# Moving side-chain steps earlier in a single-core sequence-model kernel

### Which function is being tuned?

```python
# mLSTM: projections, gates from all of q, k, v
q = einsum('bshi,hij->bshj', xmc_h, w_q)
k = einsum('bshi,hij->bshj', xmc_h, w_k) * (MLSTM_DQK ** -0.5)
v = einsum('bshi,hij->bshj', xm_h, w_v)
o = sigmoid(einsum('bshi,hij->bshj', xm_h, w_o))
gates = concatenate([q, k, v], axis=-1) @ w_if + b_if
ig, lf = gates[..., :4], log_sigmoid(gates[..., 4:])
h = mlstm_chunkwise(q, k, v, ig, lf)
# SSD: per group of 8 heads
decay = exp(where(causal, da_t[..., :, None] - da_t[..., None, :], -inf))
cb = einsum('bclgn,bcsgn->bcgls', cm, bm)
y_diag = einsum('bcgls,bcgels,bcsgep->bclgep', cb, decay, xdt)
y = (ssd + d_skip * xh) * silu(z)
y = rmsnorm(y per group, gnorm) @ w_out
```

### What was edited?

Steps are renumbered, and the lengths of the chains with them. TensorE's gate matmuls for q and k go from step 2 to 1, and for v, with its transposes, from step 2 to 0 (ScalarE's copy of the transposes from 2 to 1). TensorE's transposes of the gate rows go from step 5 to 3, and those of the SSD's time steps from 6 to 4, with the copies and loads behind them. In an SSD group the pairs of heads 4, 5 and 6, 7 go from steps 9 and 11 to 8 and 10, and all that follows them comes one step earlier.

```diff
--- before.py
+++ after.py
@@ -56,8 +56,8 @@
 
 
 STEPS = {
-    "xm": 2, "q": 3, "k": 3, "v": 3, "o": 1, "gates": 7, "z": 2, "lruc": 3, "xl": 2, "zl": 1, "ra": 1, "ix": 1,
-    "tail": 6, "heads": 64, "eo": 1, "dt": 1, "dts": 9, "xv": 1, "zs": 1, "ssd": 21, "oo": 1, "nx": 4,
+    "xm": 2, "q": 2, "k": 2, "v": 2, "o": 1, "gates": 5, "z": 2, "lruc": 3, "xl": 2, "zl": 1, "ra": 1, "ix": 1,
+    "tail": 6, "heads": 64, "eo": 1, "dt": 1, "dts": 6, "xv": 1, "zs": 1, "ssd": 20, "oo": 1, "nx": 4,
     "s5c": 7, "u": 1, "al": 1, "gv": 1, "gq": 1, "gk": 1, "gr": 1, "dec": 7, "gla": 18, "lam": 3,
     "dv": 1, "dq": 1, "diff": 15, "g12": 1, "gb": 1, "db": 1, "g0": 1, "gg": 1, "gl": 2, "s5": 178, "wo": 1,
     "up": 8, "dn": 1,
@@ -654,17 +654,17 @@
                 return where[user]
 
             def q(h, j, s):
-                if s == 2:
+                if s == 1:
                     pe.wait_ge(*at("qd", h, j))
                     gate(2 * h + j, QKV[h][0][:, j, :])
 
             def k_(h, j, s):
-                if s == 2:
+                if s == 1:
                     pe.wait_ge(*at("kd", h, j))
                     gate(8 + 2 * h + j, QKV[h][1][:, j, :])
 
             def v(h, j, s):
-                if s != 2:
+                if s == 0:
                     return
                 pe.wait_ge(*at("vf", h, j))
                 i = gate(16 + 4 * h + j, VF[:, j, :])
@@ -677,7 +677,7 @@
             def gates(s):
                 if s == 1:
                     kept.discard(holder_of("gates"))
-                if s == 5:
+                if s == 3:
                     b = take("side", "gt")
                     pe.wait_ge(*at("gl1"))
                     mm(b[:, 0:4], ROWS[2][:, 0:128], ident[0:4, 0:4])
@@ -714,7 +714,7 @@
                     mm(b[:, 0:256], ones, SQ[:, 0, 0:256]).then_inc(*pe.one(("ats", h)))
 
             def dts(s):
-                if s == 6:
+                if s == 4:
                     b = take("side", "dtt")
                     pe.wait_ge(*at("csx"))
                     idn = ident[0:64, 0:64]
@@ -735,8 +735,8 @@
                         for j in range(4):
                             i = pe.e.transpose(b[:, 128 * j:128 * j + 128], XS_[:, j, 128 * t:128 * t + 128], ident)
                         i.then_inc(*pe.one(("xt", g, t)))
-                if s in (4, 6, 9, 11):
-                    e_ = s - 4 if s < 8 else s - 5
+                if s in (4, 6, 8, 10):
+                    e_ = s - 4
                     if e_ % 4 == 0:
                         take("side", "yb", g, e_ // 4)
                         kept.add(holder_of("yb", g, e_ // 4))
@@ -749,10 +749,10 @@
                     for q, d, x in two:
                         i = mm(b[q:q + 64, c + 128:c + 256], XDT[:, 1, x], d[:, 256:384], False, True)
                     i.then_inc(*pe.one(("ymm", g, e_), ("ymm", g, e_ + 1)))
-                if s == 13:
+                if s == 12:
                     kept.discard(holder_of("yb", g, 0))
                     kept.discard(holder_of("yb", g, 1))
-                if s == 16:
+                if s == 15:
                     b = take("side", "y2s", g)
                     pe.wait_ge(*at("ysq", g))
                     mm(b[:, 0:256], ones, SQ[:, 0, 0:256]).then_inc(*pe.one(("y2s", g)))
@@ -1103,14 +1103,14 @@
                     fn(d[:, 0:256], b, ACT.Relu, bias=CST[:, h:h + 1], scale=-1.0)
                     fn(d[:, 256:384], b[:, 128:256], ACT.Relu, ("csr", g, e_), bias=CST[:, 64 + h:65 + h], scale=-1.0)
                     fn(d, d, ACT.Exp, ("dec_", g, e_), scale=-1.0)
-                if s == 13:
+                if s == 12:
                     act.wait_ge(*at("yz", g))
                     for w in range(2):
                         fn(SQ[:, w, :], flat(YB[:, 2 * w:2 * w + 2, :]), ACT.Square, ("ysqr", g))
-                if s == 17:
+                if s == 16:
                     act.wait_ge(*at("y2s", g))
                     rsqrt(RS1, bank("y2s", g)[:, 0:256], 512, ("rsy", g), ("free", "y2s", g))
-                if s == 19:
+                if s == 18:
                     act.wait_ge(*at("yn", g))
                     fn(YS2[:, 4 * g:4 * g + 4, 0:256], YB, ACT.Copy, ("y2h", g))
 
@@ -1551,7 +1551,7 @@
                 if s == 3:
                     ts(RT[3], DTR, EA, -1.0, MUL, MUL)
                     scan(CSX, ONE64, RT[3], 0.0, MUL, ADD, ("csx",))
-                if s == 8:
+                if s == 5:
                     dve.wait_ge(*at("dtt"))
                     b = bank("dtt")
                     copy(CST, b[:, 0:128])
@@ -1585,7 +1585,7 @@
                     e_ = s - 2
                     dve.wait_ge(*at("dec_", g, e_))
                     tt(DB[e_ % 4], DB[e_ % 4], CBm, MUL, ("msk", g, e_))
-                if s == 12:
+                if s == 11:
                     if g:
                         dve.wait_ge(*at("y2h", g - 1))
                     dve.wait_ge(*at("ymm", g, 7))
@@ -1597,11 +1597,11 @@
                                 MUL, ADD, ("free", "yb", g, n))
                     dve.wait_ge(*at("zsd_", g))
                     tt(YB, YB, ZB, MUL, ("yz", g))
-                if s == 18:
+                if s == 17:
                     dve.wait_ge(*at("rsy", g))
                     for j in range(4):
                         stt(YB[:, j, :], YB[:, j, :], cv("gnorm", 4 * g + j), RS1, MUL, MUL, ("yn", g))
-                if s == 20:
+                if s == 19:
                     dve.wait_ge(*at("y2h", g))
                     rest(YS2[:, 4 * g:4 * g + 4, :], YB, ("y2", g))
 
@@ -1941,7 +1941,7 @@
                     halves(("hsq", h))
 
             def ssd(g, s):
-                if s == 14:
+                if s == 13:
                     pool.wait_ge(*at("ysqr", g))
                     halves(("ysq", g))
 
@@ -2028,7 +2028,7 @@
                 if s == 4:
                     sp.wait_ge(*at("csx"))
                     load(sums, CSX, "cst")
-                if s == 7:
+                if s == 5:
                     sp.wait_ge(*at("cst"))
                     sp.wait_ge(*at("st1"))
                     for h in range(NCSB):
```

### Where does the old version spend its time?

One profiled execution on the slowest core, in us unless ns is written; L12 is line 12 of the kernel. 1 busy time (PEld: TensorE's weight loads), 2 busy tenths in 40 slices (PEclk: granted clock), 3 DMA queues, 4 the chain that ended last, 5 costly groups with the idle time before them and its releaser, 6 DMA issues.

```text
span 3236.5 us, 53604 instructions
## 1 busy us (share of the span) xinstructions
PE 3095.4 (96%) x21726; PEld 2861.1 (88%) x21726; DVE 2313.0 (71%) x3156; ACT 1830.8 (57%) x2364; POOL 537.0 (17%) x640
## 2 busy tenths in 40 slices
PE   6999898999999999998988999999999999999998
PEld 6889888889999999887977898999998888888886
DVE  6655788657788787657768788876656788888544
ACT  5554678645766666553646454454445666666443
POOL 1000000000000000113545567840001000000000
PEclk9999999999999999998989999999999999999999
DMA  5445444556555556554523444456555555555554
GB/s 202 139 155 176 137 138 143 207 190 212 180 183 178 175 182 202 173 191 177 170 98 124 137 144 145 168 171 214 183 183 190 189 191 192 189 189 190 190 191 139
DMA packets 158041, 560.50 MB, mean 173 GB/s; under 512 B 17552, under 2 KB 25808, under 8 KB 157152
## 3 DMA queue, kind: packets, MB, share of 16 engines
q1 hardware_dynamic: 157792, 557.06, 51.5%
HBM read 550.64 MB, written 6.36 MB: 172 GB/s over the span
## 4 chain that ended last, share of the span: by engine, by line
PE 68%; DVE 18%; ACT 9%; issue 3%; POOL 1%; DMA 1%; DVEq 0%; SPq 0%; ACTq 0%; POOLq 0%
PE ps L560 68%; DVE WL L1330 6%; ACT WH L907 2%; ACT L897 2%; DVE XV L1304 2%; DVE YB L1304 1%; ACT DB L897 1%; DVE BS L1293 1%; DVE XV L1300 1%; DVE YS L1293 1%; POOL TB L1915 1%; DVE DB L1293 1%; DVE X L1304 0%; DVE XP L1293 0%; ACT RS L897 0%
## 5 line engine op out<-in xcount | busy, mean ns | idle before, releaser
L560 PE MATMUL ps<-XN,WH 128*128 128x256 f32 (+1 forms) x8864 | 1860.6, 304 | 49.6 <-DVE WL L1330 28.1
L907 ACT ACTIVATE WH<-RAW 128x1024 fp32r<-128x1024 f32 x1010 | 1064.9, 1058 | 1141.1 <-PE ps L560 1094.3
L1330 DVE TENSOR_TENSOR WL<-RAW,WH 128x1024 fp32r<-128x1024 f32 x1010 | 1257.4, 1250 | 472.2 <-ACT WH L907 466.6
L560 PEld LDWEIGHTS ps<-XN,WH 128*128 128x128 f32 x8864 | 1439.3, 193 | 126.3 <-DVE WL L1330 31.3
L560 PE MATMUL ps<-XN,WL 128*128 128x256 f32 x5120 | 1447.6, 283 | 0.0
L560 PEld LDWEIGHTS ps<-XN,WL 128*128 128x128 f32 x5120 | 983.8, 192 | 0.0
L560 PE MATMUL ps<-YS,WH 128*128 128x512 f32 (+1 forms) x1088 | 369.3, 387 | 6.3 <-DVE YS L1293 3.8
L560 PE MATMUL ps<-YS,WL 128*128 128x256 f32 x1056 | 295.8, 280 | 0.0
L1915 POOL TENSOR_TENSOR RSB<-RSB,SQ 128x256 f32<-128x256 f32 x75 | 74.8, 998 | 1263.1 <-ACT SQ L897 1261.9
L560 PEld LDWEIGHTS ps<-YS,WH 128*128 128x128 f32 x1088 | 202.8, 188 | 50.2 <-DVE YS L1293 4.1
L560 PE MATMUL ps<-HS,WH 128*128 128x512 f32 x688 | 238.6, 392 | 0.0
(11 more groups left out here) (332 smaller groups left out, 3360.9 us busy)
## 6 DMA issues: line engine op xcount, KB each, us to landing
RAW<-in_w SPq DMA_DIRECT2D x1010, 512.0 KB, 3.3
CSB<-sums SPq DMA_DIRECT2D x64, 128.0 KB, 3.9
scratch<-X SPq DMA_DIRECT2D x2, 2048.0 KB, 7.6
X<-scratch SPq DMA_DIRECT2D x2, 2048.0 KB, 8.1
X<-in_x SPq DMA_DIRECT2D x4, 512.0 KB, 7.6
X<-in_x SPq DMA_DIRECT2D x1, 2048.0 KB, 8.0
out<-X SPq DMA_DIRECT2D x4, 512.0 KB, 2.6
WIF<-in_w_if SPq DMA_DIRECT2D x1, 576.0 KB, 14.3
```

Of the source, the lines that this page charges most:

```text
L560: return pe.e.matmul(dst, l, r, start=start, stop=stop, skip_group_check=True)
L907: act.e.activation(WH[:, w % NH, :], RAW[:, w % NB, :], ACT.Copy).then_inc(*act.one(("wh", w)))
L1330: dve.e.tensor_tensor(WL[:, w % NB, :], RAW[:, w % NB, :], WH[:, w % NH, :].bitcast(F32), SUB).then_inc(*dve.one(("wl", w)))
```

### How fast was the old version?

| | |
|---|---|
| time, median of 3 runs | 3238.24 us (3237.53 to 3240.8) |
| the profiled execution's own time | 3238.24 us |
| its span | 3236.5 us |
| TensorE matmul busy (PE) | 3095.4 us, 96% |
| VectorE busy (DVE) | 2313.0 us, 71% |
| ScalarE busy (ACT) | 1830.8 us, 57% |
| GpSimd busy (POOL) | 537.0 us, 17% |
| granted TensorE clock, mean | 0.984 of full speed |

### What was expected?

The prediction took TensorE to bound all stages that the change touches. Its terms summed as 12 + 5 + 6 + 17 - 3 = 37 us more, to 3275 us, range 3256 to 3290, with slower at 0.94.

### Faster or slower?

Run time went up by 0.85%.

The kernel after took 3266.76 us (median of 4 runs, 3265.41 to 3267.34) against 3239.52 us before (median of 4 runs): a ratio of 1.0085, 95% interval 1.0072 to 1.0097, so 27 us slower. The profiled execution's span went from 3236.5 to 3268.7 us, 32.2 us more: the execution profiled before took 3238.24 us, a little under its median, and the one after 3270.49 us, above all four of its timed runs.

What follows compares the result with a forecast made beforehand.

Steps and rivals of the forecast that it cites:

- v: v's gate matmul and transposes, placed directly behind the tile's own last matmul: about 0.7 us lost 16 times, 12 us.
- q: q's gate matmul waits one unit earlier for the second copy of a head: about 1.7 us in three heads, 5 us.
- Gate rows: TensorE's transposes of the gate rows: reached at 232.3 for a row still ready at 239.5, 6 us more.
- Time steps: TensorE's transposes of the SSD's time steps: the prediction's sum has no term for them.
- SSD: Matmul of heads 4 and 5 waits for VectorE's mask: 2.4 us in seven groups, 17 us; later pair free.
- Given back: Last SSD group's chain ends a step earlier, taking 3 us off the 3.82 us wait at the output projection.

### Why the prediction came true in its direction and size, and where its sum was wrong

The main cause is waits of TensorE, which bounds these stages, and a slower clock behind them. With its small matmuls earlier in its program, TensorE waits for VectorE's results, which come no sooner, and the weight matmuls behind stand still: its idle time grew by 19.3 us between the two profiled executions, whose spans differ by 32.2 us. Behind the long waits the granted clock fell to its lower level, 1.2 GHz; the same matmuls kept TensorE busy 12.9 us longer. By timed runs the change cost 27 us, where 37 us were forecast. The direction and the mechanism, an engine that waits in order, were right. That the number came within 10 us is partly luck: 12 us for v that did not come stand against 8 us for the time steps and, by the trace, some 9 us for the clock in the SSD stage and 2 to 3 us at the gate rows, all left out.

- v: the prediction put 12 us on v (0.7 us, 16 times, which is 11), as if its gate matmul followed its own tile directly. That was a misreading: `if s == 0: return` lets step 1 run, so VectorE still had a unit for the copy. This step failed. In the trace after no matmul waits for v's copy, and weight loads wait for it 0.7 us in all; with q, k and v moved alone the kernel took 3244.17 us against 3241.6 us, a difference of 2.6 us that could be none.
- q: 5 us were forecast for waits behind VectorE's convolution, 1.7 us in each of three heads. The waits for q's copy rose from 3.4 to 7.8 us, by 1.6 us in the first head and 1.4 us in each of two others, and one of 1.1 us behind VectorE's evacuation of another tile (XMP) went: 3.3 us more. Right in kind; the sum was too large by the wait that went.
- Gate rows: a wait of 7.2 us was forecast from 1.37 us and two units; it came out at 7.12 us. The term was mis-sized only by the clock. From 238 to 248 us, around the end of the wait, it stood at 0.52 of full, and the delay (how much later the same weight matmul starts than in the kernel before) grew by 8.1 us across the step, not 6. With the gate rows alone moved the kernel took 3244.49 us against 3238.13 us, 6.4 us more.
- Time steps: the diff moves TensorE's transposes there from step 6 to 4, and the prediction gave them nothing. This step failed: VectorE's scan ends only at 787.7 us, TensorE waits 5.0 us for it, and with this part alone moved the kernel took 3246.58 us against 3238.13 us, 8.5 us more. The method used for the gate rows (the time at which the row is ready, less the time at which TensorE would ask two units earlier) would have found most of it: in the trace before, the scan ended at 777.8 and the transposes ran at 779.3, so two units of 2.9 us earlier TensorE asks at 773.5, a wait of 4.3 us.
- SSD: a wait of 2.4 us behind the next group's convolution was forecast in seven groups, and 2.31 us was measured in seven. Three things were left out. The pair of heads 6 and 7, taken as free, waits 0.32 us. The wait of 1.59 us for the first pair of heads in seven groups, there before, goes; that the group before ends its chain sooner fits this, but no run isolates it. And the clock of the stage falls from 1.00 to 0.98. By place in the program the delay grew by 17.9 us, close to the 17 us forecast, for partly other reasons: the waits for the masked heads grew by only 7.6 us, from 11.1 to 18.7, and about 10 us are left for the clock. A granted clock of 0.98 over the 500 us of the stage, in place of 1.00, is the same size: 0.02 of 500 us is 10 us. And in the one of the seven groups whose clock stayed at 1.00 behind the wait, the last two pairs of heads start 7.13 us apart, in the six others 8.55 to 8.64 us: about 1.5 us each, 9 us in all. With the SSD groups alone moved the kernel took 3253.26 us against 3238.13 us, 15.1 us more.
- Given back: of the wait of 3.82 us at the output projection 3 us were to go; 2.2 us of it stayed, so the wait gave back 1.6 us and the term was too large, but the delay fell by 3.8 us there. The other 2.2 us are mostly the clock, by which the forecast was helped: behind the longer wait the kernel before ran at 0.83 of full clock over 1322 to 1330 us, the kernel after at 1.00 over 1354 to 1362 us, right behind its own wait.

That the clock costs time was put to the test: with the whole change, and matmuls of constants run during the long waits, the SSD stage went back to a granted clock of 1.00 and its delay grew by 10.4 us in place of 17.9 us, though TensorE had more work. So about 7.5 of the stage's 17.9 us were the clock's, and somewhat more, as the extra matmuls also cost 1.3 us in the last group, which has no such wait to fill. In the timed median it gave 5 us (3261.56 against 3266.76 us) where 13 us were expected, with intervals of the two ratios that overlap, so the size of the clock's share over the whole kernel rests on the trace of one execution each. Beside waits longer by 5.75 us at the gate rows and 5.0 us at the time steps, 2 to 3 us of the 8.1 and 7.7 us are left. At the gate rows the extra matmuls gave 2.4 us back, so there the clock is shown; at the time steps they gave 0.6 us, with part of the low clock still there, and its share is only worked out.

The Trainium skill, page "TensorE: Matmul & The Clock Gate", section "HAM oscillation — how this bites in real kernels", describes a kernel whose matmul engine drops to the low clock at each wait for DMA and pays for it each time. The trace agrees in kind, for waits on VectorE, though not for each: the SSD stage ran at 1.00 before, with seven waits of 1.59 us, and at 0.98 after, where the clock fell at six of seven waits of 2.31 us, to 0.76 around one. In two kernels that left the SSD's steps alone, one wait of that stage came out at 2.66 and at 2.48 us, and the clock fell there too, once in each.

### What carries over to other kernels?

Before a step of the bounding engine is moved ahead in its program, find for each of its waits when the result is ready and when the engine would ask; slack that looks unused may cover another engine's queue, here a convolution of 2.4 us ahead of the mask. Do that for every step that the diff moves: the one not looked at (the time steps, 8.5 us alone) cost more than the ones priced with care were off. Then read each condition as code, for which values of the step it runs: `== 0: return` is not `== 0`.

### What was not expected of the hardware?

Waits of 2.31 us, in seven SSD groups of about 68 us each and with TensorE busy 96% of the stage, were enough to bring the granted clock of the stage from 1.00 to 0.98: it fell at six of the seven waits, and none of seven waits of 1.59 us before had done this. The matmuls of a pair of heads that took 0.87 us took 1.20 us behind such a wait. Filling 1.89 us of the wait with matmuls of no use, which left 0.58 us idle, kept the clock at 1.00 and made the stage shorter.
